# The rotation back of a state-space scan added up on VectorE instead of in PSUM, and a small fp32 product moved

### Which function is being tuned?

```python
def s5_mixer(u, lam_re, lam_im, log_dt, b_re, b_im, c_re, c_im, d):
    ...
    _, _, xr, xi = lax.associative_scan(_complex_linear_combine, (a_r, a_i, bu_r, bu_i), axis=1)
    y = jnp.einsum('blgp,gip->blgi', xr, c_re.astype(f32)) - jnp.einsum('blgp,gip->blgi', xi, c_im.astype(f32))
    y = y.reshape(bsz, l, S5_WIDTH) + d.astype(f32) * u.astype(f32)

def ssd_mixer(z, xbc, dt_raw, conv_w, conv_b, dt_bias, a_log, d, norm_w):
    ...
    dt = jax.nn.softplus(dt_raw.astype(f32) + dt_bias.astype(f32))
```

### What was edited?

The rotation back now makes four products into `xr_`, `xi_`, `tmp1` and `tmp2` and adds them in pairs on VectorE, so that TensorE has two terms per output step instead of four. ScalarE's sine and cosine wait for the state on VectorE instead of the output products. The copies of the first z rows go to other space. The output products of steps 3 and 4 and the dt product move in among the z units. The dt product takes plain fp32 operands, 16 products instead of 32, into another PSUM bank, from which VectorE reads it with one addition before the convolution; the splitting of its weights goes. Declarations of signals and tiles are left out of the diff.

```diff
@@ -156,7 +155,7 @@
         rot_r, rot_i, tmp1, tmp2 = (cut(arena, 4896 + i * S5N, 4, SEQ) for i in range(4))
         sn, cs = [cut(arena, 8992 + i * S5N, 4, SEQ) for i in (0, 2)], [cut(arena, 8992 + i * S5N, 4, SEQ) for i in (1, 3)]
         phi, turn = cut(arena, 13088, 4, SEQ), cut(arena, 14112, 4, SEQ)
-        zhalf = cut(arena, 6944, TT, HALF)
+        zhalf = cut(arena, 8992, TT, HALF)
         xflat = xn[:, :, :].rearrange("p a b -> p (a b)")
         xr_, xi_ = cut(xflat, 0, 4, SEQ), cut(xflat, S5N, 4, SEQ)
 
@@ -590,11 +588,10 @@
                         pe.wait_ge(frames_ready.sem, frames_ready.at(L, 2))
                     if c >= 2:
                         pe.wait_ge(ys5_pre.sem, ys5_pre.at(L, c - 1))
-                    terms = ((Cr, xr_), (Ci, xi_), (Cr, sn[c % 2]), (Ci, cs[c % 2]))
-                    for part, (mat, val) in enumerate(terms):
+                    for part, (mat, val) in enumerate(((Cr, xr_), (Ci, xi_))):
                         for b in range(4):
                             m = nc.tensor.matmul(M[4 + c % 2][32 * b:32 * b + 32, 0:SEQ], mat[:, 4 * c + b, :],
-                                                 val[:, b, :], start=(part == 0), stop=(part == 3))
+                                                 val[:, b, :], start=(part == 0), stop=(part == 1))
                     m.then_inc(y_full.sem, 1)
 
                 columns_T(J_U + 1, U_UQKVX + 2, wT, between=lambda: s5_inputs(0))
@@ -627,11 +624,25 @@
                     columns_T(J_X + n, U_UQKVX + 10 + 2 * n, wT)
                 s5_inputs(3)
                 columns_T(J_X + 4, U_UQKVX + 18, wT)
-                s5_outputs(2)
-
-                rows_N(lambda tt: job(J_Z + tt), U_Z, 4, 2, HALF, wT)
-                rows_N(lambda tt: job(J_Z + 2 + tt), U_Z + 4, 4, 2, HALF, wT,
-                       lambda v, tt: s5_outputs(3) if (v, tt) == (0, 0) else None)
+
+                def dt_product():
+
+                    pe.wait_ge(bu_read.sem, bu_read.at(L, 4))
+                    for tt in range(TT):
+                        for kt in range(KT):
+                            m = nc.tensor.matmul(M[0][:, tt * 16:(tt + 1) * 16], hT32[:, kt, tt * P:(tt + 1) * P],
+                                                 pr("wdt")[:, kt * 16:(kt + 1) * 16], start=(kt == 0), stop=(kt == KT - 1))
+                    m.then_inc(dt_full.sem, 1)
+
+                def among_z(v, tt):
+                    if (v, tt) == (1, 0):
+                        dt_product()
+                    if (v, tt) == (3, 0):
+                        s5_outputs(3)
+
+                rows_N(lambda tt: job(J_Z + tt), U_Z, 4, 2, HALF, wT,
+                       lambda v, tt: s5_outputs(2) if (v, tt) == (2, 0) else None)
+                rows_N(lambda tt: job(J_Z + 2 + tt), U_Z + 4, 4, 2, HALF, wT, among_z)
 
                 pe.wait_ge(p_ready.sem, p_ready.at(L, 1))
                 for G in range(KVH):
@@ -639,18 +650,6 @@
                         t = nc.tensor.transpose(M[2 + G][:, j * P:(j + 1) * P], sc0[:, 4 * G + j, :], ident)
                     t.then_inc(pT_full.sem, 1)
 
-                pe.wait_ge(ys5_pre.sem, ys5_pre.at(L, 4))
-                pe.wait_ge(wdt_ready.sem, wdt_ready.at(L, 1))
-                pe.wait_ge(h_split.sem, h_split.at(L, 1))
-                for tt in range(TT):
-                    for kt in range(KT):
-
-                        ts, out = slice(tt * P, (tt + 1) * P), M[5][:, tt * 32:(tt + 1) * 32]
-                        m = nc.tensor.matmul(out, h_hi[:, kt, ts], wdt[:, kt, :, :].rearrange("p a c -> p (a c)"),
-                                             start=(kt == 0), stop=False)
-                        m = nc.tensor.matmul(out[:, 0:16], h_lo[:, kt, ts], wdt[:, kt, 0, :], start=False,
-                                             stop=(kt == KT - 1))
-                m.then_inc(dt_full.sem, 1)
                 pe.wait_ge(pT_ready.sem, pT_ready.at(L, 2))
                 for G in range(KVH):
                     m = nc.tensor.matmul(M[4][64 * G:64 * G + 64, :], vN[:, 0, 64 * G:64 * G + 64],
@@ -658,12 +657,14 @@
                 m.then_inc(o_full.sem, 1)
 
                 pe.wait_ge(p_ready.sem, p_ready.at(L, 2))
+                pe.wait_ge(dt_read.sem, dt_read.at(L, 1))
                 for kb in range(TT):
                     for G in range(KVH):
                         for j in range(REP):
                             t = nc.tensor.transpose(M[2 * kb + G][:, j * P:(j + 1) * P],
                                                     sc1[:, 4 * G + j, kb * P:(kb + 1) * P], ident)
                         t.then_inc(pT_full.sem, 1)
+                pe.wait_ge(h_split.sem, h_split.at(L, 1))
                 for n in range(2):
                     columns_T(J_GAB + n, U_GAB + 2 * n, hT)
                 pe.wait_ge(pT_ready.sem, pT_ready.at(L, 6))
@@ -901,12 +902,11 @@
                 def trig(c, between=None):
                     act.wait_ge(frac_ready.sem, frac_ready.at(L, c + 1))
                     if c >= 2:
-                        act.wait_ge(y_full.sem, y_full.at(L, c - 1))
+                        act.wait_ge(state_ready.sem, state_ready.at(L, c - 1))
                     sin_cos(turn, sn[c % 2], cs[c % 2], turn, -1.0, between).then_inc(trig_ready.sem, 1)
 
                 turns(0)
                 trig(0, lambda: evac(J_U, uT[:, 0:2, :]))
-                A(wdt[:, :, 0, :], pr("wdt").rearrange("p (k c) -> p k c", k=KT), ACT.Copy).then_inc(wdt_rounded.sem, 1)
                 turns(1)
                 evac(J_U + 1, uT[:, 2:4, :])
                 evac(J_Q, qT[:, 0:2, :], scale=HD ** -0.5)
@@ -940,7 +940,7 @@
                     A(esink[:, tt, :], sinkd[:, tt, :], ACT.Exp).then_inc(exp_ready.sem, 1)
                     evac(J_X + 3 + tt, xbcT[:, 6 + 2 * tt:8 + 2 * tt, 3:3 + SEQ])
                 A(h_hi[:, :, :], hT32, ACT.Copy).then_inc(h_rounded.sem, 1)
-                act.wait_ge(tmp_free.sem, tmp_free.at(L, 1))
+                act.wait_ge(state_ready.sem, state_ready.at(L, 3))
                 evac(J_Z, zhalf[:, 0, :])
                 evac(J_Z + 1, zhalf[:, 1, :])
 
@@ -1457,14 +1457,9 @@
                     TTn(rot_i, bi, C, ALU.mult).then_inc(bu_read.sem, 1)
                     dve.drain()
                     TTn(rot_r, rot_r, tmp2, ALU.add)
-                    i = TTn(rot_i, rot_i, tmp1, ALU.subtract)
-                    if c == 3:
-                        i.then_inc(tmp_free.sem, 1)
+                    TTn(rot_i, rot_i, tmp1, ALU.subtract)
                     dve.drain()
                     if c == 0:
-                        dve.wait_ge(wdt_rounded.sem, wdt_rounded.at(L, 1))
-                        TTn(wdt[:, :, 1, :], pr("wdt").rearrange("p (k c) -> p k c", k=KT),
-                            wdt[:, :, 0, :].bitcast(F32), ALU.subtract).then_inc(wdt_ready.sem, 1)
                         fractions(1)
                     for v in (rot_r, rot_i):
                         for b in range(4):
@@ -1474,10 +1469,12 @@
                         s5_out(c - 1)
                     dve.drain()
                     TTn(xr_, rot_r, C, ALU.mult)
+                    TTn(tmp1, rot_i, S, ALU.mult)
                     TTn(xi_, rot_r, S, ALU.mult)
-                    dve.drain()
-                    TTn(C, rot_i, C, ALU.mult)
-                    STT(S, rot_i, -1.0, S, ALU.mult, ALU.mult).then_inc(state_ready.sem, 1)
+                    TTn(tmp2, rot_i, C, ALU.mult)
+                    dve.drain()
+                    TTn(xr_, xr_, tmp1, ALU.subtract)
+                    TTn(xi_, xi_, tmp2, ALU.add).then_inc(state_ready.sem, 1)
                     if c < 2:
                         fractions(c + 2)
                     if c == 1:
@@ -1489,6 +1486,9 @@
 
                 dve.wait_ge(h_rounded.sem, h_rounded.at(L, 1))
                 TTn(h_lo[:, :, :], hT32, h_hi[:, :, :].bitcast(F32), ALU.subtract).then_inc(h_split.sem, 1)
+                dve.wait_ge(dt_full.sem, dt_full.at(L, 1))
+                TTn(dts, M[0][:, 0:32].rearrange("p (t h) -> p t h", t=TT), bc(pr("dtb"), 1, [P, TT, 16]),
+                    ALU.add).then_inc(dt_read.sem, 1)
                 V.memset(xbcT[:, :, 0:3], 0.0)
                 cw = pr("convw").rearrange("p (c k) -> p c k", k=4)
                 for j in (J_X + 3, J_X + 4):
@@ -1518,12 +1518,6 @@
                 dve.wait_ge(ys5_gelu.sem, ys5_gelu.at(L, 1))
                 TTn(b_lo[:, 4:8, :], uT[:, :, :], b_hi[:, 4:8, :].bitcast(F32), ALU.subtract).then_inc(ys5_ready.sem, 1)
 
-                dve.wait_ge(dt_full.sem, dt_full.at(L, 1))
-                dt4 = M[5][:, 0:64].rearrange("p (t a h) -> p t a h", t=TT, a=2)
-                TTn(dts, dt4[:, :, 0, :], bc(pr("dtb"), 1, [P, TT, 16]), ALU.add)
-                dve.drain()
-                TTn(dts, dts, dt4[:, :, 1, :], ALU.add)
-                dve.drain()
                 TS(sp_d, dts, -1.0, None, ALU.mult)
                 dve.drain()
                 TTn(sp_a, sp_d, dts, ALU.max).then_inc(dt_arg.sem, 1)
```

(6 more changed lines are left out.)

### Where does the old version spend its time?

How to read it: one execution, slowest core, us unless ns; L and a number is a source line. 1 busy time by engine, 2 the same in 40 slices (tenths; PEclk the granted TensorE clock), 3 DMA queues, 4 the chain that set the end, 5 groups by cost and what they waited for, 6 DMA issues and landing times.

```text
span 2172.8 us, 26301 instructions
## 1 busy us (share of the span) xinstructions
PE 1806.6 (83%) x7490; PEld 1095.8 (50%) x7490; DVE 1527.7 (70%) x3151; ACT 984.3 (45%) x2371; POOL 902.1 (42%) x646
## 2 busy tenths in 40 slices
PE   5999997488788788787889999874888888788886
PEld 5868996344244244332458699863343343343332
DVE  5895385676877876867758934846777777778765
ACT  5447443344444444444444464442444444444443
POOL 1016765134344444344410176832444444444462
PEclk9999999789999999999999999986999999999999
DMA  4334443199999999999933443514999999999997
GB/s 179 116 129 137 153 165 126 65 422 421 422 422 422 422 422 422 422 421 420 395 107 116 135 151 132 184 47 178 421 421 421 422 422 422 422 422 422 419 412 299
DMA packets 103429, 655.95 MB, mean 302 GB/s; under 512 B 11440, under 2 KB 11440, under 8 KB 35504
## 3 DMA queue, kind: packets, MB, share of 16 engines
q0 software_dynamic: 73728, 536.90, 59.5%
q1 hardware_dynamic: 29616, 117.98, 15.9%
HBM read 652.74 MB, written 2.10 MB: 301 GB/s over the span
## 4 chain that ended last, share of the span: by engine, by line
PE 19%; DVE 11%; DMA 11%; issue 3%; ACT 2%; DVEq 2%; POOL 2%; ACTq 0%; POOLq 0%
DMA arena<-in_table,idx 11%; PE psum L545 8%; PE psum L404 3%; DVE psum L1313 2%; PE psum L405 2%; PE psum L406 2%; POOL arena L352 1%; PE psum L403 1%; DVE arena L1504 1%; ACT gates L1064 1%; DVE xn L1117 1%; PE psum L416 1%; DVE arena L1471 0%; ACT small L1061 0%; PE psum L719 0%
## 5 line engine op out<-in xcount | busy, mean ns | idle before, releaser
L545 PE MATMUL psum<-arena,gates 128*128 128x512 f32 x2048 | 1004.1, 637 | 264.6 <-ACT gates L1064 263.9
L352 POOL DMA_INDIRECT arena<-in_table,idx x512 | 600.3, 1173 | 815.2 <-PE psum L545 602.9
L1313 DVE CUSTOM_DVE_ANT_0 psum<-arena,xn 128x1024 f32<-128x1024 f32 x512 | 631.7, 1234 | 290.1 <-DMA arena<-in_table,idx 258.0
L545 PEld LDWEIGHTS psum<-arena,gates 128*128 128x128 f32 x2048 | 387.3, 200 | 848.6 <-ACT gates L1064 485.4
L371 POOL TENSOR_TENSOR w_lo<-ring,w_hi 128x1024 fp32r<-128x1024 f32 x112 | 290.9, 2613 | 352.7 <-ACT w_hi L881 352.2
L1059 ACT ACTIVATE small<-small 128x1 f32<-128x1 f32 x512 | 102.7, 201 | 558.8 <-DVE small L1313 558.3
L404 PE MATMUL psum<-h_hi,w_hi 128*128 128x256 f32 x800 | 240.4, 300 | 3.0 <-DVE h_lo L1163 2.9
L405 PE MATMUL psum<-h_lo,w_hi 128*128 128x256 f32 x800 | 226.7, 283 | 0.0
L406 PE MATMUL psum<-h_hi,w_lo 128*128 128x256 f32 x800 | 226.6, 283 | 0.0
L1064 ACT ACTIVATE gates<-const,small 128x128 f32<-128x128 f32 x512 | 205.6, 402 | 36.4 <-issue 0.9
L881 ACT ACTIVATE w_hi<-ring 128x1024 fp32r<-128x1024 f32 x112 | 118.0, 1065 | 115.8 <-PE psum L406 93.1
(11 more groups left out here) (299 smaller groups left out, 2123.3 us busy)
## 6 DMA issues: line engine op xcount, KB each, us to landing
ring<-in_units SPq DMA_DIRECT2D x176, 512.0 KB, 3.5
zs<-in_wq SPq DMA_DIRECT2D x16, 1024.0 KB, 8.9
arena<-in_table,idx POOLq DMA_INDIRECT x512, 12.8
par<-in_par SPq DMA_DIRECT2D x2, 799.0 KB, 6.4
arena<-in_mem SPq DMA_DIRECT2D x1, 1024.0 KB, 6.5
x<-in_x SPq DMA_DIRECT2D x1, 1024.0 KB, 8.6
memT_scratch<-arena SPq DMA_DIRECT2D x1, 1024.0 KB, 5.0
uT<-in_g_ffn SPq DMA_DIRECT2D x2, 512.0 KB, 6.0
```

Source lines behind the costliest of these rows:

```text
L352: pool.indirect_dma_start(out=rows[:, k % SLOTS, :], out_offset=None, in_=table_d, in_offset=bass.IndirectOffsetOnAxis(ap=idx[:, tt, k:k + ...
L545: m = nc.tensor.matmul(M[2 * tt + half][:, :], diag[:, k % 4, :], rows[:, k % SLOTS, D + half * HALF:D + (half + 1) * HALF], start=(first ...
L1313: V.tensor_tensor_reduce(out=junk, in0=rows[:, s, 0:D], in1=xn[:, tt, :], scale=1.0, scalar=0.0, op0=ALU.mult, op1=ALU.add, accum_out=act_ ...
```

### How fast was the old version?

| what | before |
|---|---|
| time, median of 3 runs (lowest to highest) | 2178.55 us (2168.74 to 2180.14) |
| profiled execution: its own time / its span | 2174.57 / 2172.8 us |
| busy share: TensorE, VectorE, ScalarE, GpSimd | 83%, 70%, 45%, 42% |
| stretch 60 to 166 us: TensorE / VectorE busy | 104.7 / 98.5 of 106 us, granted clock 1.00 |
| stretch 166 to 190 us: TensorE / VectorE busy | 22.8 / 11.9 of 24 us, granted clock 0.86 |
| stretch 190 to 250 us: TensorE / VectorE busy | 59.4 / 28.3 of 60 us, granted clock 1.00 |
| first layer's 32 dt products: first start, last start | 162.03, 165.49 us |
| ScalarE: last score copied out; sine of step 3 starts | 89.44; 90.79 us, after a wait of 1.36 us for the output products |

### Did it help?

The kernel now needs 0.63% more time.

| | before | after |
|---|---|---|
| median time, us | 2174.97 (6 runs, 2168.74 to 2180.14) | 2188.07 (6 runs, 2186.39 to 2193.72) |
| ratio to before, 95% interval | | 1.0063 [1.0044, 1.0083] |
| profiled execution: time / span, us | 2174.57 / 2172.8 | 2188.20 / 2186.4 |

A forecast was written before the change was run, and what follows sets the result against it. VectorE's chain of waits was taken to bound the second layer: its last dt row 4.4 us later, 9 us over two layers, with a possible clock loss of 1 to 3 us per layer; forecast 2189 us, range 2176 to 2200.

The forecast's parts named there:

- Main cause, as forecast: Second layer's chain of waits: VectorE's last dt row, the weight unit and TensorE's start 4.4 us later; two layers 9 us.
- Where VectorE's extra work hides: Four S5 steps, 2.3 us each: first hidden, second 0.2 us over the old start, steps three and four 4.6 us.
- the dt product does not halve: TensorE's dt product, 3.5 us from first start to last, was to halve, being set by its weight loads.
- the saving: TensorE's work in the stage: 5.6 us less per layer, from output steps (about 1 us each) and the dt product.
- The clock: TensorE idle 4 to 7 us ahead of the weight unit; another clock fall could cost 1 to 3 us per layer.

### Why was the prediction right, and where its steps missed?

The forecast was slower, 2189 us; 2188.07 us was measured, 13 us over a median before of 2174.97 us. The hit to 1 us is partly luck. The forecast started from a median before of 2178.55 us, 3.6 us higher than the later one, and its own step was 10.5 us; over the stage of the change the profiles have 14.3 us. A median too high and a step too small cancelled.

Some names first. VectorE takes off whole turns from the angle of an S5 step in a "fractions" operation; the lateness below is counted from that of step 3. The "last dt row" is the operation of VectorE's dt chain for whose result ScalarE waits; behind it ScalarE makes the high half and GpSimd the low half of the fourth gate weight unit, and TensorE multiplies by it. Point by point:

- **Main cause, as forecast: VectorE's path to its last dt row got longer, and TensorE waits for it over one weight unit.** After the change the row comes 102.3 and 102.0 us after the fractions operation in the two layers, against 96.3 us before, and TensorE stands 4.65 and 4.46 us before the fourth gate weight unit, against 0.3 us before. In the kernel before, with nothing but two more 128x1024 operations on VectorE in each of the four S5 steps, TensorE waits 4.7 and 4.85 us there and the time was 2187.89 us, ratio 1.0063 [1.0046, 1.0080]; the change itself has 1.0063. TensorE's halved output products end in front of that wait and gain nothing.
- **Where VectorE's extra work hides.** Forecast: the first step's 2.3 us in a wait of 2.78 us for ScalarE, the second's in 2.06 us and ScalarE's earlier start, the last two in full. The wait of 2.78 us is now 0.72 us and the other is gone. From the fractions operation of step 3 to the end of step 4 (start of the first reciprocal behind it) VectorE needs 69.9 instead of 65.3 us in the first layer, 4.6 us more, and 4.9 us more in the second; the forecast had 4.8 us.
- **Missed: VectorE now waits for TensorE's output product of step 4.** The forecast had the last dt row 4.4 us later with nothing else in its way. It came 6.0 and 5.7 us later in the two layers. The change moved this product behind three z units and the dt product; it ends at 158.6 us, VectorE is there at 157.2 us, and the wait and what follows it cost 1.9 us in the first layer and 1.1 us in the second. With the product one unit earlier that wait was gone in the second layer and the row 1.2 us earlier; the kernel took 2185.06 us, ratio 1.0044 [1.0028, 1.0061]. In the first layer of that profile the clock had fallen, and the row came no earlier.
- **Missed with it: the additions are not the only limit.** With the two additions left out the changed kernel still took 2191.64 us; VectorE then waits 2.71 us for the dt product and 4.33 us for the output product of step 4, and in the second layer its row stands at the same 102.0 us. Without the additions and with both products earlier it was 2179.59 us (1.0009 [0.9997, 1.0022]). The additions are enough to make the loss, and the new places are enough to keep it.
- **Missed: the dt product does not halve.** Forecast: 16 instead of 32 products, set by their weight loads, so half of 3.5 us. The 16 plain fp32 products are 32 matmul records at 0.11 us and take 3.5 us again. The output products save 4 us of TensorE's work per layer, so the saving is 4 us, not 5.6 us. It did not matter to the time, since TensorE waits; with the dt product left as it was before and only the rotation changed, the kernel took 2188.13 us. The Trainium skill (FP8 and Floating Point Precision, "TensorE Precision Notes") says that true fp32 makes four passes through the array. The trace agrees for wide products as a time, not as a count of records: a plain product with 256 columns is two records of 0.22 us, 3.7 times the 0.12 us of a split one. For the dt product the columns do not set the price: a record costs 0.11 us with 16 columns and with 32. That fits the weight loads as the limit, one for each record, but no run separates it.
- **The clock, forecast at 1 to 3 us per layer: 1.4 us.** Behind the 4.65 us wait the granted clock was 0.50, which is 1.2 GHz, for about 3 us; from the start of the fourth unit to the attention product it takes 4.44 instead of 3.06 us. The Trainium skill (TensorE: Matmul & The Clock Gate, "HAM oscillation — how this bites in real kernels") tells of the same thing, idle gaps between bursts that send the array back to the lower level so that the next burst starts cold. That is what these rows show.

The sum as measured: the fourth unit 5.9 and 5.6 us later in the two layers and 1.4 us each for the clock, 14.3 us together. The profiled executions differ by 13.6 us. Of the 0.7 us between, 0.4 us is an earlier start: the changed kernel came to the stage at 77.14 instead of 77.51 us. The rest is not traced.

### What carries over to other kernels?

Work moved from a full engine to another full engine is worth what the chain of waits says, not what the busy shares say: sum the extra operations on the receiver up to the point where the others wait for it, and subtract only the waits that it really has on that way. Then look where the moved products themselves are read; a small product put later in TensorE's order can become a second limit that stays hidden until the first is taken away. Undoing the first alone then tells little (2191.64 us here), and adding the suspected cost alone to the kernel before tells most. Even that added cost is not the change's own: here it made VectorE 5.5 us late by work alone, where the change did it with less work and a wait of 1.1 to 1.9 us, so the equal ratios are partly chance.

### What did the runs show of the hardware that was not expected?

- The granted clock can fall behind a short wait, in some executions. TensorE waits 0.95 us before the attention scores in both layers of all eight kernels profiled. In the first layer of five (before, after, the rotation changed alone, two more operations on VectorE, and no additions with both products earlier) the clock stayed at 1.00. In the other three (output product of step 4 earlier, no additions alone, and the high half of the fourth gate unit made ahead) it was 0.56 to 0.62 between 83 and 88 us and 0.50 in the 5 us after them, and TensorE came to the z units 4.5 us late. Up to there the first and the last of these three run the same program as the changed kernel, which kept its clock; what decides it is not shown.
- A busy TensorE can lose its clock as well. In the run without additions and with both products earlier TensorE was busy all through 1216 to 1225 us, with 16-column dt products first, and the clock went from 0.91 to 0.50; the next z unit took 6.3 instead of 3.5 us. After the change, with the dt product one unit later, the clock stayed at 1.00 there in the profile; with the product in that same later place and the high half of the fourth gate unit made ahead, it was 0.79 and 0.87 in the 10 us from 1235 us on.
- A longer wait need not cost more clock. Before the first attention product TensorE waits 1.25 us before the change and 5.47 us after it (first layer), and the clock was 0.50 from 168 to 172 us in both.
- A running operation of GpSimd can hold one of VectorE's. While GpSimd makes the low half of a weight unit (2.5 us), one 128x256 operation of VectorE's convolution takes 2.4 to 2.6 us instead of 0.48 us. Three do so after the change, and four where the high half of the fourth gate unit was made ahead: 2.1 us more for the same thirty operations.
- Taking a wait away can cost more than the wait. With the high half of the fourth gate unit made before ScalarE's wait for the dt row, TensorE's wait moved from this unit to the transposes behind the attention product, and what followed ran at 0.50 for 10 us: the kernel took 2201.26 us, 13 us more than the changed one.
